# Delta heads: 8-row diagonal blocks of the triangular inverse on VectorE, four block levels on TensorE

### What does this kernel compute?

```python
kb = kc * bc[..., None]
lmat = jnp.where(i > j, jnp.einsum('nbhid,nbhjd->nbhij', kb, kc) * decay, 0.0)
rhs = jnp.concatenate([vc * bc[..., None], kb * jnp.exp(gam)[..., None]], axis=-1)
sol = lax.linalg.triangular_solve(lmat, rhs, left_side=True, lower=True, unit_diagonal=True)
u, w = sol[..., :dv], sol[..., dv:]
...
def step(state, inp):
    v_new = u_c - jnp.einsum('bhck,bhkv->bhcv', w_c, state)
    o = jnp.einsum('bhck,bhkv->bhcv', qd_c, state) + jnp.einsum('bhij,bhjv->bhiv', qk_c, v_new)
    state = state * cd_c[..., None, None] + jnp.einsum('bhck,bhcv->bhkv', kd_c, v_new)
```

### What was edited?

Blocks of 8 rows (levels 0, 1 and 2 of the doubling) are now solved by forward substitution on VectorE (`solve_blocks`): the blocks are gathered, transposed, and seven rows are found one after the other, each by a product and a sum of a few elements per partition, with the growing inverse in PSUM bank 6. TensorE keeps four block levels, transposes the solved blocks once, and ScalarE copies that transpose (`copy_inverse`). The decay factors of a head, made by ScalarE and VectorE, move from the first unit behind it to its own last unit, ahead of the high part of the weights and the tanh in ScalarE's order, and TensorE's transposes of v wait for them (`d_bb`). The copy of the first remaining level stands behind the root of q in ScalarE's order. The output of a head moves one unit later on VectorE. Loops of the heads begin one head later on VectorE and SyncE, and the transposes of weights among them are dealt out accordingly.

```diff
+SOLVED = 8
+FIRST_LEVEL = 2
+UPDATES = LEVELS - 1 - FIRST_LEVEL
+LEVEL_FIRST = (1, 11), (2, 0), (2, 6), (2, 11)
+LEVEL_SECOND = (1, 13), (2, 2), (2, 8), (2, 13)
...
+        known = place("dn_known", [P, 4 * SOLVED, 32], F32, at_known)
+        masked = place("dn_masked", [P, 4, P // SOLVED + 1, SOLVED], F32, at_known + 4 * T * 4 - 4 * (P + SOLVED) * 4)
+        solved = bank[6][:, 0:P].rearrange("p (c n) -> p c n", c=4)
+        egc = bank[6][:, T - 4:T]
+        terms = place("dn_terms", [P, 4, 32 // SOLVED, SOLVED], F32, r1 + 3 * T * 4 + 512)
+        packed_l = place("dn_packed", [P, 4, SOLVED], F32, r1 + 3 * T * 4 + 1024)
+        one32 = place("dn_one32", [P, 32], F32, r1 + 3 * T * 4 + 1344)
+        minus = place("dn_minus", [P, P], F32, r1 + 3 * T * 4 + 1472)
+        inside = place("dn_inside", [P, P], F32, offset["acst"] + 4 * T * 4)
...
                 if j == 0 and k == 0:
                     pe.wait_ge(d_nrm, h * 2 + 2)
                     for c in range(4):
-                        mm = nc.tensor.matmul(bank4[3][:, c, :], cc(dk[p], c), cc(dq[p], c), start=True, stop=True,
+                        mm = nc.tensor.matmul(bank4[4][:, c, :], cc(dk[p], c), cc(dk[p], c), start=True, stop=True,
                                               skip_group_check=True)
                     mm.then_inc(d_p1, 1)
                     for c in range(4):
-                        mm = nc.tensor.matmul(bank4[4][:, c, :], cc(dk[p], c), cc(dk[p], c), start=True, stop=True,
+                        mm = nc.tensor.matmul(bank4[3][:, c, :], cc(dk[p], c), cc(dq[p], c), start=True, stop=True,
                                               skip_group_check=True)
                     mm.then_inc(d_p1, 1)
                     for c in range(4):
                         mm = nc.tensor.transpose(bank4[5][:, c, :], cc(dk[p], c), ident)
                     mm.then_inc(d_p1, 1)
                     pe.wait_ge(bank_free[0], h * 2 + (B_DN // 2 + 2))
+                    pe.wait_ge(d_bb, h + 1)
                     for c in range(4):
                         mm = nc.tensor.transpose(bank4[6][:, c, :], cc(dv[p], c), ident)
                     mm.then_inc(d_p1, 1)
-                if j == 0 and k == 12:
-                    pe.wait_ge(d_b0, h + 1)
+                if j == 1 and k == 6:
+                    pe.wait_ge(d_x, h * (UPDATES + 1) + 1)
+                    pe.wait_ge(d_kv, h + 1)
                     for c in range(4):
-                        mm = nc.tensor.transpose(bank4[3][:, c, :], cc(bt[0], c), ident)
-                    mm.then_inc(d_b0t, 1)
-                if j in (1, 2) and k in (0, 6, 11):
-                    lv = 3 * (j - 1) + (0, 6, 11).index(k)
-                    pe.wait_ge(d_x, h * LEVELS + lv + 1)
-                    pe.wait_ge(d_bt, h * (LEVELS - 1) + lv + 1)
+                        mm = nc.tensor.transpose(bank4[5][:, c, :], cc(XT, c), ident)
+                    mm.then_inc(d_xt, 1)
+                if (j, k) in LEVEL_FIRST:
+                    lv = FIRST_LEVEL + LEVEL_FIRST.index((j, k))
+                    if lv == FIRST_LEVEL:
+                        pe.wait_ge(d_xc, h + 1)
+                    pe.wait_ge(d_x, h * (UPDATES + 1) + lv - FIRST_LEVEL + 1)
+                    pe.wait_ge(d_bt, h * UPDATES + lv - FIRST_LEVEL + 1)
                     for c in range(4):
                         if lv < LEVELS - 2:
                             mm = nc.tensor.matmul(packed(bank[3], c, lv), cc(bt[(lv + 1) % 2], c),
@@ -943,12 +964,12 @@
                         else:
                             mm = nc.tensor.matmul(bank4[3][:, c, :], cc(bt[(lv + 1) % 2], c), cc(X, c), start=True,
                                                   stop=True, skip_group_check=True)
-                    if 0 < lv < LEVELS - 1:
+                    if lv > FIRST_LEVEL:
                         for c in range(4):
                             mm = nc.tensor.transpose(bank4[6][:, c, :], cc(X, c), ident)
                     mm.then_inc(d_t1, 1)
-                if j in (1, 2) and k in (2, 8, 13):
-                    lv = 3 * (j - 1) + (2, 8, 13).index(k)
+                if (j, k) in LEVEL_SECOND:
+                    lv = FIRST_LEVEL + LEVEL_SECOND.index((j, k))
                     pe.wait_ge(d_t1c, copied(h, lv))
...
+            def decays(h):
+
+                act.wait_ge(d_bc, (h + 1) * 32)
+                nc.scalar.activation(eg[:, :], BG[:, :], ACT.Exp).then_inc(d_eg, 1)
+                act.wait_ge(d_dd, h + 1)
+                nc.scalar.activation(dec[:, :], dec[:, :], ACT.Exp).then_inc(d_dec, 1)
+                act.wait_ge(d_kc, h + 1)
+                step(nc.scalar.activation(kcol[:, :], kcol[:, :], ACT.Exp))
+                nc.scalar.activation(egc, gcol[:, :], ACT.Exp).then_inc(d_egc, 1)
+                step.sync()
+
+            def copy_inverse(h):
+
+                act.wait_ge(d_xt, h + 1)
+                nc.scalar.activation(X[:, :], bank[5][:, :], ACT.Copy).then_inc(d_xc, 1)
+
             def delta_part(h, p, j):
                 if j == 0:
-                    act.wait_ge(d_bc, (h + 1) * 32)
-                    nc.scalar.activation(eg[:, :], BG[:, :], ACT.Exp).then_inc(d_eg, 1)
-                    act.wait_ge(d_dd, h + 1)
-                    nc.scalar.activation(dec[:, :], dec[:, :], ACT.Exp).then_inc(d_dec, 1)
-                    act.wait_ge(d_kc, h + 1)
-                    step(nc.scalar.activation(kcol[:, :], kcol[:, :], ACT.Exp))
-                    nc.scalar.activation(egc[:, :], gcol[:, :], ACT.Exp).then_inc(d_egc, 1)
-                    step.sync()
                     act.wait_ge(d_p1, h * 4 + 4)
                     for c in range(4):
                         nc.scalar.activation(cc(kdec, c), bank4[5][:, c, :], ACT.Copy, scale=kcol[:, c:c + 1])
@@ -1381,13 +1410,13 @@
                         ins = nc.scalar.activation(cc(vb, c), bank4[6][:, c, :], ACT.Copy, scale=bcol[:, c:c + 1])
                     ins.then_inc(d_kv, 1)
...
-                if j in (1, 2):
-                    for lv in range(3 * j - 2, 3 * j):
+                if j == 2:
+                    for lv in range(FIRST_LEVEL + 2, LEVELS - 1):
...
                 for j in range(4):
                     if not first:
                         delta_part(h - 1, 1 - p, j)
+                    if j == 1 and not first:
+                        copy_inverse(h - 1)
                     if j in (1, 2):
                         root_qk(h, j - 1)
+                    if j == 1 and not first:
+                        copy_level(h - 1, FIRST_LEVEL)
 
                     if j == 0:
                         act.wait_ge(bank_free[1], h * 2 + B_DN // 2)
                     if not first:
                         ahead_of_unit(h - 1, j)
+                    if j == 3:
+                        decays(h)
                     high(j % 2, h * 2 + (B_DN // 2 + j // 2 + 1))
...
             def next_level(h, lv):
 
-                if lv < LEVELS - 2:
+                if FIRST_LEVEL < lv < LEVELS - 2:
                     v.tensor_tensor(r4(bt[lv % 2]), bank4[4], level(lv + 2), ALU.mult).then_inc(d_bt, 1)
-                dve.wait_ge(d_xx, h * (LEVELS - 1) + lv + 1)
-                dve.wait_ge(d_x, h * LEVELS + lv + 1)
+                dve.wait_ge(d_xx, h * UPDATES + lv - FIRST_LEVEL + 1)
+                dve.wait_ge(d_x, h * (UPDATES + 1) + lv - FIRST_LEVEL + 1)
...
-                if j < 2:
-                    next_level(h, 3 * j)
+                if j == 1:
+                    next_level(h, FIRST_LEVEL + 1)
...
+            def decay_terms(h):
+
+                for x, n in ((bcol, 0), (gcol, 32)):
+                    step(v.tensor_copy(x[:, :], bycol[:, :, h + n] if isinstance(h, int) else
+                                       bycol[:, :, bass.ds(h + n, 1)].rearrange("p c a -> p (c a)")))
+                dve.wait_ge(d_bc, (h + 1) * 32)
+                step.sync()
+                for c in range(4):
+                    ins = v.scalar_tensor_tensor(cc(dec, c), cc(BG, c), gcol[:, c:c + 1],
+                                                 cst[:, C_NEG:C_NEG + P], ALU.subtract, ALU.add)
+                ins.then_inc(d_dd, 1)
+                v.tensor_tensor(kcol[:, :], BG[:, P - 1::P], gcol[:, :], ALU.subtract).then_inc(d_kc, 1)
+
+            def decay_factors(h):
+
+                dve.wait_ge(d_egc, h + 1)
+                step(v.scalar_tensor_tensor(nbeg[:, :], bcol[:, :], -1.0, egc, ALU.mult, ALU.mult))
+                dve.wait_ge(d_dec, h + 1)
+                v.tensor_tensor(bt[0][:, :], dec[:, :], BB[:, :], ALU.mult).then_inc(d_bb, 1)
+
+            def solve_blocks(h):
+
+                dve.wait_ge(d_p1, h * 4 + 1)
+                dve.wait_ge(d_bb, h + 1)
+                step(v.tensor_tensor(bank[4][:, :], bank[4][:, :], bt[0][:, :], ALU.mult))
+                step.sync()
+                step(v.tensor_tensor(masked[:, :, 0:P // SOLVED, :].rearrange("p c g s -> p c (g s)"), bank4[4],
```

(181 more changed lines are left out.)

8 lines of the change are left out of this document (5 added, 3 removed).

### Where does the old version spend its time?

How to read it: one execution, slowest core, us unless ns; L and a number is a source line. 1 busy time by engine, 2 the same in 40 slices (tenths; PEclk the granted TensorE clock), 3 DMA queues, 4 the chain that set the end, 5 groups by cost and what they waited for, 6 DMA issues and landing times.

```text
span 4826.9 us, 66035 instructions
## 1 busy us (share of the span) xinstructions
PE 4642.5 (96%) x24602; PEld 4186.0 (87%) x24602; DVE 2780.6 (58%) x4289; ACT 1655.7 (34%) x2209; POOL 2414.5 (50%) x1220
## 2 busy tenths in 40 slices
PE   3899999999999999999989999999999999999998
PEld 2788887788888888878859999999999999999997
DVE  7343422555555554254555688777772666666664
ACT  2322221444444444222233333322323333333333
POOL 2333333322232222333434688877775767767663
PEclk7999999999999999999999999999999999999999
DMA  9487778878777666567645566599996888888883
GB/s 368 159 269 251 252 237 286 286 252 257 250 249 251 221 221 200 210 246 242 258 153 196 185 200 207 177 325 356 355 354 239 292 307 323 302 315 311 308 322 124
DMA packets 370464, 1244.73 MB, mean 258 GB/s; under 512 B 47712, under 2 KB 113376, under 8 KB 313088
## 3 DMA queue, kind: packets, MB, share of 16 engines
q1 hardware_dynamic: 242576, 834.77, 51.2%
q0 software_dynamic: 49152, 268.67, 14.8%
q10 hardware_dynamic: 78576, 139.36, 8.3%
HBM read 1039.48 MB, written 201.59 MB: 257 GB/s over the span
## 4 chain that ended last, share of the span: by engine, by line
PE 53%; issue 35%; POOL 8%; DMA 1%; DVE 1%; ACT 1%; POOLq 0%; ACTq 0%; SPq 0%; DVEq 0%
PE bank L1047 7%; PE bank L1051 7%; PE bank L1049 7%; PE bank L1134 7%; PE bank L1136 7%; PE bank L1135 7%; POOL lo L641 7%; PE bank L730 3%; PE bank L732 3%; PE bank L734 3%; POOL lo L651 1%; PE bank L744 1%; POOL G_d L689 1%; DMA half<-ada_late 0%; DMA cf<-act_d 0%
## 5 line engine op out<-in xcount | busy, mean ns | idle before, releaser
L641 POOL TENSOR_TENSOR lo<-raw,hi 128x2048 fp32r<-128x2048 f32 x168 | 772.4, 4598 | 1632.6 <-ACT hi L1193 1632.6
L651 POOL TENSOR_TENSOR lo<-raw,hi 128x1024 fp32r<-128x1024 f32 x376 | 905.0, 2415 | 453.2 <-ACT hi L1510 449.4
L730 PE MATMUL bank<-xh,hi 128*128 128x512 f32 x2336 | 980.1, 420 | 17.4 <-POOL lo L641 9.7
L734 PE MATMUL bank<-xh,lo 128*128 128x512 f32 x2336 | 918.0, 393 | 0.0
L732 PE MATMUL bank<-xl,hi 128*128 128x512 f32 x2336 | 915.6, 392 | 0.0
L1510 ACT ACTIVATE hi<-raw 128x1024 fp32r<-128x1024 f32 x528 | 546.9, 1057 | 928.2 <-PE bank L1051 764.8
L1047 PE MATMUL bank<-xh,hi 128*128 128x384 f32 (+1 forms) x2176 | 740.9, 341 | 18.1 <-DVE xl L1788 8.8
L1051 PE MATMUL bank<-xh,lo 128*128 128x384 f32 (+1 forms) x2176 | 737.0, 339 | 0.0
L1049 PE MATMUL bank<-xl,hi 128*128 128x384 f32 (+1 forms) x2176 | 736.8, 339 | 0.0
L1134 PE MATMUL bank<-CH,hi 128*128 128x384 f32 x2048 | 692.6, 338 | 4.7 <-POOL lo L651 3.8
L1136 PE MATMUL bank<-CH,lo 128*128 128x384 f32 x2048 | 686.9, 335 | 0.0
(11 more groups left out here) (319 smaller groups left out, 6499.7 us busy)
## 6 DMA issues: line engine op xcount, KB each, us to landing
raw<-stream SPq DMA_DIRECT2D x528, 512.0 KB, 5.9
raw<-stream SPq DMA_DIRECT2D x168, 1024.0 KB, 6.9
turn_in<-stream SPq DMA_DIRECT2D x256, 512.0 KB, 5.8
rows_d<-turn_out SPq DMA_DIRECT2D x512, 256.0 KB, 5.5
half<-ada_late SPq DMA_DIRECT2D x128, 512.0 KB, 4.6
arow<-stream SPq DMA_DIRECT2D x32, 1024.0 KB, 5.8
G_d<-dn_zero ACTq DMA_DIRECT2D x16, 1536.0 KB, 6.7
act_d<-etile ACTq DMA_DIRECT2D x128, 192.0 KB
```

What stands on the lines that cost most here:

```text
L641: nc.gpsimd.tensor_tensor(lo[s][:, :], raw[s][:, :], hi[s][:, :].bitcast(F32), ALU.subtract).then_inc(raw_used[s], 1)
L651: nc.gpsimd.tensor_tensor(lo_h[slot], raw_h[h % 4], hi_h[slot].bitcast(F32), ALU.subtract).then_inc(f_lo[h % 4], 1)
L730: nc.tensor.matmul(out, hi[slot][:, w], at_k(x[0], k), start=(k == 0), stop=False, skip_group_check=True)
L734: mm = nc.tensor.matmul(out, lo[slot][:, w], at_k(x[0], k), start=False, stop=(k == KT - 1), skip_group_check=True)
```

### How fast was the old version?

| | before |
|---|---|
| time, median of 3 runs | 4828.09 us (4824.23 to 4834.16) |
| profiled execution, its own time (its span) | 4826.9 us |
| TensorE matmul busy | 4642.5 us (96%) |
| TensorE weight load busy | 4186.0 us (87%) |
| VectorE busy | 2780.6 us (58%) |
| ScalarE busy | 1655.7 us (34%) |
| GpSimd busy | 2414.5 us (50%) |

### Did it help?

New time over old: 1.0081, so slower.

| | before | after |
|---|---|---|
| time, median | 4828.41 us (4824.23 to 4834.16) | 4871.57 us (4854.77 to 4872.48) |
| span of the profiled execution | 4826.9 us | 4870.3 us |
| TensorE matmuls, all (instructions) | 24602 | 23962 |
| VectorE busy | 2780.6 us | 2904.0 us |
| mean granted TensorE clock, 890 to 1900 us | 1.00 | 0.96 |

The kernel became slower: ratio 1.0081, 95% interval 1.0062 to 1.0099. TensorE has 640 matmul records fewer, 40 in each head, and yet each head takes longer.

A forecast was written before the change was run, and what follows sets the result against it. The prediction took TensorE to bound the heads: 4.1 us saved per head, 65 us over 16 heads, less 2.7 us returned in 15 heads, about 40 us. That left 25 us: 4802 us, range 4768 to 4832 us.

The forecast's parts named there:

- what is saved: TensorE in each head: two first and two second products and two transpose groups fewer, 4.1 us, 65 us over 16 heads.
- the wait for the decays: Decays before ScalarE's tanh, moving it 1.4 us, then about 1.5 us on VectorE: TensorE's transposes of v about 1.4 us late.
- The second wait, for the copy behind ScalarE's root: First level's copy stands behind the root of q, 3.85 us on ScalarE; TensorE's second product waits 1.3 us.
- the solve's 14 dependent steps: VectorE's solve: 0.25 us per step; at 0.5 it ends 3.5 us later, TensorE waits in unit 1, time about 4850 us.

### Why was the prediction wrong?

The kernel was forecast to get 26 us faster, to 4802 us, and got 43 us slower, to 4871.57 us.

**What bounds the kernel, and what is saved: right.** The forecast took TensorE for the bound in the heads and counted 4.1 us of small matmuls saved in each. With the main loss removed, the last heads took 64.37 us against 67.7 us before, 3.3 us less, with 1.0 us of the foreseen wait and about 0.4 us of another still in it; by that sum about 4.7 us are saved, an estimate.

**The step that failed: the wait for the decays, sized 1.4 us, measured 4.2 us a head.** The forecast saw that TensorE's transposes of v would now wait for ScalarE's decays and then for "about 1.5 us on VectorE". That is what three VectorE instructions (the gate's product, a small step, and the product of decay and beta) take together in the trace before: 0.69, 0.17 and 0.684 us. There the last one ran with GpSimd idle. The change moves it to where GpSimd makes the low part of the next weights, and there it takes 3.94 us in all 16 heads: both its operands are in SBUF, and it ends 0.54 us after GpSimd's instruction does, which takes 4.51 us. That collision is the main cause of the outcome. With GpSimd held back until the product was done, and nothing else changed, the product took 0.683 us, TensorE's wait fell from 67.2 to 15.2 us, about 1 us a head, and the kernel took 4825.38 us, a ratio of 0.9991 (0.9981 to 1.0) to the kernel before: 46 us of loss removed. The Trainium skill, in "Trainium Architecture — The Big Picture", What this means for kernel authors, says that the ports shared by VectorE and GpSimd are "an exclusive lock (not a bandwidth split)"; its "GPSIMD Engine Reference", Specifications, names two SBUF inputs as a case of contention. The trace agrees with both: 3.94 us instead of 0.684, and 0.689 us for an instruction with one operand in PSUM under the same low part.

**A term that was missing: the clock.** The forecast priced an idle microsecond of TensorE at a microsecond. Over the 4.8 us behind the 4.2 us wait the granted clock is 0.50 (1.2 GHz) in nine heads and 0.64 to 0.71 in seven, and at 0.50 products start 0.43 us apart instead of 0.23. With TensorE kept busy by 3.9 us of repeated transposes in that wait, the kernel took 4847.8 us, 24 us less. This is part of the 46 us, not beside it.

**The second wait, for the copy behind ScalarE's root, sized 1.3 us: about 0.4 us.** The forecast charged two table loads and two activations, 3.85 us. The first table load runs while ScalarE waits for the root's input, and only 2.5 us stand behind that input. TensorE's weight loads waited 5.8 us for the copy in 15 heads.

**Named as the strongest way to a slower kernel, and not the one: the solve's 14 dependent steps.** They were counted at 0.25 us each and feared at 0.5. They take 0.19 to 0.29 us, 3.82 us together with the gaps, 0.27 us each, and the blocks are ready 7.2 us before TensorE uses them.

**Not seen at all: heads 2 to 11.** With the collision gone the kernel is level with before and not 26 us faster. The last heads are 3.3 us shorter each, but heads 2 to 11, where VectorE makes ten transposes of weight halves instead of eight, took 66.6 to 72.3 us against 67.7 (the kernel before made ten in heads 2 to 10, at 67.7 us a head). Two waits of TensorE hold there, 16.0 us each in all, with clock losses behind them.

One of them, for the square of q, begins at the turn of VectorE's loop over these heads, after which VectorE stood for 3.1 to 3.4 and 1.6 to 1.8 us. With that loop written out these stands went, and the time fell from 4825.38 to 4815.01 us. A transfer of instructions lies in or just ahead of each of the eight stands, and starts 2.0 us ahead of the end of the first of a turn and 1.8 us ahead of the end of the second. The "Runtime: NRT & Kernel Launch" page of the Trainium skill, Instruction fetch mechanics, says that a taken branch out of the instructions at hand must fetch its target first. The stands and the transfers agree with it. The late VectorE then met GpSimd a second time: an instruction on 12 columns took 2.77 to 3.22 us instead of 0.13 beside the next low part. By that difference it makes 2.6 to 3.1 us of each of the four waits of 4.0 us, an estimate.

The other wait, for the state that VectorE copies late because it waits for loaded weights (97.2 us in all, 2.0 us before the change), stays open: moving the store's wait out of the way of those loads gave 4 us, within the noise. That the loads are late because two transposes now stand back to back was only read from the timeline and not tried.

Of the 70 us between forecast and measurement the first collision makes about 46 and the turn of the loop about 10; the rest stays open.

### What carries over to other kernels?

A duration read from a trace holds for the neighbours it had there: when an instruction moves, look up what the other engines do at its new place, and for a VectorE instruction with two SBUF operands, or a small one like that on 12 columns here, whether GpSimd is at work. If it must stay beside a long GpSimd instruction that nobody needs soon, hold that one back with a semaphore; here this cost TensorE no wait and gave 46 us. A wait of TensorE like the one of 4.2 us here is to be charged with the half clock behind it as well.

### What did the runs show of the hardware that was not expected?

- VectorE's product of two SBUF tensors of 128x512 took 3.94 us beside GpSimd's subtraction of 4.51 us, and 0.68 us alone; it ended 0.54 us after GpSimd in every head. Another such product, which began 0.71 us before the end of a low part (1478.48), took 1.26 us and so ended 0.55 us after it.
- An instruction on 12 columns with a single tensor operand, SBUF to SBUF, was held as well: 2.77 to 3.22 us beside a low part instead of 0.13. Not held beside a low part were an instruction of two operands with one in PSUM (0.69 us) and a transpose from SBUF to SBUF (1.23 us at 1104.96 in the run with GpSimd held back).
- After TensorE's idle 4.2 us the granted clock was 0.50 in nine heads of 16 and 0.64 to 0.71 in the others, over 4.8 us. Where its waits were of about 1 us alone, in the last heads with GpSimd held back, it stayed at 1.00 (1650 to 1900 us).
- A turn of VectorE's longer loop cost 3.1 to 3.4 us and then 1.6 to 1.8 us of standing still; the loop of the kernel before, two heads as well but with fewer instructions, shows no such stand, and from 1030 to 1620 us no transfer on the instruction queue that made two at each turn's stands.
